# Weights requested and split earlier at the start of the stages of a four-layer trunk

**Profiler page.** How to read it: one execution, slowest core, us unless ns; L and a number is a source line. 1 busy time by engine, 2 the same in 40 slices (tenths; PEclk the granted TensorE clock), 3 DMA queues, 4 the chain that set the end, 5 groups by cost and what they waited for, 6 DMA issues and landing times. The chain is left out here.

```text
span 3235.8 us, 73791 instructions
## 1 busy us (share of the span) xinstructions
PE 3000.1 (93%) x30684; PEld 2799.9 (87%) x30684; DVE 1855.9 (57%) x3389; ACT 1316.1 (41%) x2335; POOL 76.5 (2%) x140
## 2 busy tenths in 40 slices
PE   6989899999999898699999889999989898899998
PEld 5875579999999788599999889999979755899997
DVE  4346557636577665666365666636543466576364
ACT  3235544424365333244233684423322355443232
POOL 0001100000000000000000000000000011000000
PEclk9999999999999899799999989999989999999999
DMA  6543414232322001323223222322266343142222
GB/s 195 194 128 128 154 47 151 81 112 83 86 80 85 25 2 47 118 98 141 99 86 83 94 66 99 136 96 94 78 159 202 112 151 131 48 161 88 95 83 79
DMA packets 151729, 339.46 MB, mean 105 GB/s; under 512 B 58628, under 2 KB 84868, under 8 KB 139028
## 3 DMA queue, kind: packets, MB, share of 16 engines
q1 hardware_dynamic: 142484, 296.04, 28.4%
q0 software_dynamic: 7424, 37.76, 3.3%
q10 hardware_dynamic: 1536, 1.60, 0.2%
HBM read 318.40 MB, written 32.12 MB: 108 GB/s over the span
## 5 line engine op out<-in xcount | busy, mean ns | idle before, releaser
L629 ACT ACTIVATE ffn_pre_sb<-all_ps 128x520 f32<-128x520 f32 x168 | 101.8, 606 | 568.0 <-PE all_ps L547 287.5
L267 PE MATMUL all_ps<-all_x_hi_sb,all_first_hi_sb 128*128 128x260 f32 x1328 | 287.4, 298 | 44.7 <-DVE all_first_lo_sb L361 17.2
L693 DVE SCALAR_TENSOR_TENSOR ffn_conv_sb<-ffn_pre_sb,ffn_conv_w_sb,ffn_conv_sb 128x512 f32<-128x512 f32 x176 | 132.2, 751 | 312.0 <-ACT ffn_conv_sb L631 312.0
L547 PE MATMUL all_ps<-all_x_hi_sb,ffn_w_hi_sb 128*128 128x260 f32 x1408 | 283.9, 283 | 2.5 <-DVE all_x_lo_sb L255 2.5
L547 PE MATMUL all_ps<-all_x_hi_sb,ffn_w_lo_sb 128*128 128x260 f32 x1408 | 283.1, 282 | 0.0
L547 PE MATMUL all_ps<-all_x_lo_sb,ffn_w_hi_sb 128*128 128x260 f32 x1408 | 281.8, 281 | 0.0
L267 PE MATMUL all_ps<-all_x_lo_sb,all_first_hi_sb 128*128 128x260 f32 x1328 | 272.1, 287 | 1.8 <-issue 1.8
L267 PE MATMUL all_ps<-all_x_hi_sb,all_first_lo_sb 128*128 128x260 f32 x1328 | 272.2, 287 | 0.0
L547 PE MATMUL all_ps<-all_x_hi_sb,all_first_hi_sb 128*128 128x260 f32 x1280 | 260.5, 285 | 11.6 <-DVE all_first_lo_sb L668 8.5
L267 PEld LDWEIGHTS all_ps<-all_x_hi_sb,all_first_hi_sb 128*128 128x128 f32 x1328 | 211.3, 194 | 58.9 <-issue 27.5
L547 PE MATMUL all_ps<-all_x_hi_sb,all_first_lo_sb 128*128 128x260 f32 x1280 | 259.4, 284 | 0.0
(11 more groups left out here) (528 smaller groups left out, 6867.1 us busy)
## 6 DMA issues: line engine op xcount, KB each, us to landing
ffn_raw_sb<-ffn_w_in SPq DMA_DIRECT2D x44, 1024.0 KB, 4.8
all_first_raw_sb<-ffn_w_in SPq DMA_DIRECT2D x40, 1024.0 KB, 4.8
nsa_ring_sb<-sel_pages SPq DMA_DIRECT2D x152, 128.0 KB, 2.5
nsab_page_slot_sb<-cmp_pages SPq DMA_DIRECT2D x64, 256.0 KB
all_xn_t_sb<-cmp_pages SPq DMA_DIRECT2D x64, 256.0 KB
all_first_raw_sb<-nsa_w_in SPq DMA_DIRECT2D x28, 512.0 KB, 6.0
all_first_raw_sb<-ffn_w_out SPq DMA_DIRECT2D x16, 768.0 KB, 4.2
ffn_raw_sb<-ffn_w_out SPq DMA_DIRECT2D x16, 768.0 KB, 4.2
```

What stands on the lines that cost most here:

```text
L267: mm = pe.matmul(out(h), w, x[:, h * H:(h + 1) * H], start=start and k == 0, stop=stop and k == 2)
L547: mm = pe.matmul(psf[:, bank + h, 0:H], wp[w[0]][:, w[1]:w[1] + P], xp[:, h * H:(h + 1) * H], start=start and k == 0, stop=stop and k == 2)
L629: act.activation(pre[:, s, vg, 2:2 + N].rearrange("p (h n) -> p h n", h=2), src, ACT.Copy)
L693: own.did(dve.scalar_tensor_tensor(y[:, 0:T], x[:, 1:1 + T], w[1], y[:, 0:T], ALU.mult, ALU.add))
```

**Starting point.**

| | before |
|---|---|
| median of 3 runs | 3235.5 us (3232.04 to 3236.49) |
| the profiled execution's own time | 3237.6 us |
| its span | 3235.8 us |
| mean granted TensorE clock | 0.972 |
| TensorE matmul busy | 3000.1 us (93%) |
| VectorE busy | 1855.9 us (57%) |
| ScalarE busy | 1316.1 us (41%) |
| data read and written | 318.40 MB and 32.12 MB |

**Task.**

```python
for li in range(DEPTH):
    hn = rmsnorm(x, norm_mix_g[li])
    ...                      # kind 0: nsa_call(j, hn); kind 1: gdn_mixer(hn, ...); kind 2: lru_mixer(hn, ...)
    x = x + y
    y, fb = conv_ffn(rmsnorm(x, norm_ffn_g[li]), ffn_conv[li], ffn_w_in[li], ffn_conv_w[li], ffn_w_out[li])
    x = x + y
return rmsnorm(x, norm_final_g), ...

def lru_mixer(h, ...):
    gate, xb = jnp.split(h @ w_in, 2, axis=-1)
    xc, new_buf = causal_conv(xb, conv_buf, conv_w)
    ...
    log_a = -LRU_C * r * jax.nn.softplus(-lam)     # r: a sigmoid of xc times w_ga
    a = jnp.exp(log_a)
    ...
```

**Patch.** In attention (both layers) the loads of units 2 and 3 are issued before the page table, and each later unit's load takes the place of the one before it in the order. In the recurrent stage unit 3 is split among the normalized activations (ScalarE) and right after them (VectorE), and the decay rates move behind the first convolution and the low part of unit 4. In the load stage the first piece of x is issued before the gains, the square root's table is loaded at the start, four casts to bfloat16 move into the first attention stage, and unused constants go. In the feed-forward stage ScalarE splits the second tile's weights before the first normalized activation tile, not after it.

```diff
 # load stage
-        ahead = Ahead(sc, g, g.norm_g[:, 0, :], lambda act, m: act.wait_ge(x_in[m // 2], 16))
+        ahead = Ahead(sc, g, g.norm_g[:, 0, :], lambda act, m: act.wait_ge(x_in[m // 2], 16), False)
-            sp.dma_start(g.norm_g[:], d["norm_g"]).then_inc(gains_in, 16)
             for c in range(4):
                 sp.dma_start(g.xt[:, 2 * c:2 * c + 2], d["x_t"][:, 2 * c:2 * c + 2]).then_inc(x_in[c], 16)
+                if c == 0:
+                    sp.dma_start(g.norm_g[:], d["norm_g"]).then_inc(gains_in, 16)
...
             sp.wait_ge(loaded, 16)
+            sp.wait_ge(turned, 64)
...
             act.wait_ge(made, 1)
+            act.activation(g.unused[:, 0:1], g.eps[:, 0:1], ACT.Sqrt)
             act.wait_ge(gains_in, 16)
...
-            dve.wait_ge(loaded, 16)
-            dve.tensor_copy(g.ident16[:, 0, :], g.ident)
...                                        # four casts, now in the first attention stage behind w.rest(dve, 4)
 # Ahead.act
-        if m == KT - 2:
+        if m == KT - 2 and self.table_late:
             act.activation(g.unused[:, 0:1], g.eps[:, 0:1], ACT.Sqrt)
 # feed-forward stage, ScalarE
-            norm.lead(act, 0)
             split(0, 1, 2 * KT * P, c=1)
-            for kt in range(1, KT):
+            for kt in range(KT):
                 norm.lead(act, kt)
 # recurrent stage, ScalarE
             for kt in range(KT):
                 norm.lead(act, kt)
+                if kt == KT - 2:
+                    act.wait_ge(projected, 1)
+                    w_in.lead(act, 3)
...
-            act.wait_ge(abs_done, 1)
-            act.activation(rtmp[:, 1, :], rtmp[:, 0, :], ACT.Exp, scale=-1.0).then_inc(exp_done, 1)
...
-            w_in.lead(act, 3)
+            act.wait_ge(projected, 2)
+            w_in.lead(act, 4)
             act.wait_ge(scaled, 2)
             act.activation(g.unused[:, 0:1], g.eps[:, 0:1], ACT.Copy).then_inc(copied, 1)
-            w_in.lead(act, 4)
+            act.wait_ge(abs_done, 1)
+            act.activation(rtmp[:, 1, :], rtmp[:, 0, :], ACT.Exp, scale=-1.0).then_inc(exp_done, 1)
 # recurrent stage, VectorE
             norm.dve(dve, between)
+            w_in.rest(dve, 3)
             norm.scale(dve, 1, raw[:, 0, :]).then_inc(scaled, 1)
...
-            dve.wait_ge(exp_done, 1)
-            log1p_of(own, dve, rate[:, 0, :], rtmp[:, 1, :], (rtmp[:, 2, :], rtmp[:, 3, :]))
...
+            def rates():
+                dve.wait_ge(exp_done, 1)
+                log1p_of(own, dve, rate[:, 0, :], rtmp[:, 1, :], (rtmp[:, 2, :], rtmp[:, 3, :]))
...
-                w_in.rest(dve, 2 * n + 3)
+                if n >= 1:
+                    w_in.rest(dve, 2 * n + 3)
                 w_in.rest(dve, 2 * n + 4)
                 if n >= 1:
                     recur(n - 1)
+                else:
+                    rates()
 # attention projections, sync queue
+            w_load(2)
+            w_load(3)
             sp.dma_start(v.table[:], d["page_table"]).then_inc(v.table_in, 16)
             for u in range(1, 22):
-                if u > 1:
-                    w_load(u)
+                if 3 <= u < 21:
+                    w_load(u + 1)
```

More of the change, by code:

```diff
@@ L50 @@
 CONST_PARTS = [("ident", 128), ("ones", 128), ("neg_upper", 128), ("strict_t", 128), ("same16", 128),
-               ("pair16", 128), ("pair32", 128), ("pair64", 128), ("causal", 128), ("rope_swap", 128),
-               ("four_sum", 128), ("cmp_mask", 4 * PCMP), ("cmp_any", 4), ("new_mask", B), ("block_no", 16)]
+               ("pair16", 128), ("pair32", 128), ("causal", 128),
+               ("four_sum", 128), ("cmp_mask", 4 * PCMP), ("cmp_any", 4), ("block_no", 16)]
 CONST_AT, _at = {}, 0
@@ L110, with __init__ @@
 class Ahead:
-    def __init__(self, sc, g, gain, added):
-        self.g, self.gain, self.added = g, gain, added
+    def __init__(self, sc, g, gain, added, table_late=True):
+        self.g, self.gain, self.added, self.table_late = g, gain, added, table_late
         self.hi, self.lo = g.parts
@@ L378, in load_stage @@
         sc = Scope(nc, ctx, "load")
-        other = sc.sb("other_half", [P, 2, P])
         ones = sc.sb("ones", [P, P])
@@ L400, in _ @@
                     a = CONST_AT[name][0]
-                    sp.dma_start(other[here, k, :], d["consts"][there, a:a + P]).then_inc(turned, 16)
+                    sp.dma_start(g.other[here, k, :], d["consts"][there, a:a + P]).then_inc(turned, 16)
             sp.wait_ge(loaded, 16)
+            sp.wait_ge(turned, 64)
         @block.tensor
@@ L419, in _ @@
             dve.memset(g.eps[:], EPS)
-            dve.memset(g.bias_one[:], 1.0)
             dve.memset(ones[:], 1.0).then_inc(made, 1)
@@ L1023, in _ @@
             dve.scalar_tensor_tensor(rtmp[:, 0, :], lam, -1.0, lam, ALU.mult, ALU.max).then_inc(abs_done, 1)
-            dve.wait_ge(exp_done, 1)
-            log1p_of(own, dve, rate[:, 0, :], rtmp[:, 1, :], (rtmp[:, 2, :], rtmp[:, 3, :]))
[L1026 to L1032, removed]
+            def rates():
+                dve.wait_ge(exp_done, 1)
+                log1p_of(own, dve, rate[:, 0, :], rtmp[:, 1, :], (rtmp[:, 2, :], rtmp[:, 3, :]))
+                own.did(dve.tensor_scalar(rtmp[:, 0, :], lam, -1.0, 0.0, ALU.mult, ALU.max))
+                own.settle()
+                own.did(dve.tensor_tensor(rate[:, 0, :], rate[:, 0, :], rtmp[:, 0, :], ALU.add))
+                own.settle()
+                own.did(dve.tensor_scalar(rate[:, 1, :], rate[:, 0, :], -8.0, None, ALU.mult))
+                own.settle()
+                dve.tensor_scalar(rate[:, 0, :], rate[:, 0, :], 4.0, None, ALU.mult).then_inc(rate_done, 1)
             def recur(n):
@@ L2491, in _ @@
             w.rest(dve, 4)
+            if layer == 0:
+                for k, (plain, half) in enumerate(((g.ident, g.ident16), (g.causal, g.causal16))):
+                    dve.tensor_copy(half[:, 0, :], plain)
+                    dve.tensor_copy(half[:, 1, :], g.other[:, k, :])
             dve.wait_ge(small_in, 32)
@@ L3178, in trunk_program @@
         g.eps = sc.sb("eps", [P, 1])
-        g.bias_one = sc.sb("bias_one", [P, 1])
         g.ident16 = sc.sb("ident16", [P, 2, P], BF16)
         g.causal16 = sc.sb("causal16", [P, 2, P], BF16)
[L3182 to L3185, removed]
+        g.other = sc.sb("other_half", [P, 2, P])
+        g.ident, g.ones, g.neg_upper, g.strict_t, g.same16, g.pair16, g.pair32 = [
+            const(g, n) for n in ("ident", "ones", "neg_upper", "strict_t", "same16", "pair16", "pair32")]
+        g.causal, g.four_sum, g.cmp_mask, g.cmp_any, g.block_no = [
+            const(g, n) for n in ("causal", "four_sum", "cmp_mask", "cmp_any", "block_no")]
         first = [nsa_first(d, 0), gdn_first(d), lru_first(d), nsa_first(d, 1), None]
```

**Predicted.** TensorE's order of matmuls was taken to bound the kernel, with only waits at stage starts to win. Attention 14, recurrence 6, load stage 3 and feed-forward 2 us sum to 25 us less: 3210.5 us, range 3200 to 3221.

**After the run.** The edit saved 1.4% of the run time.

The changed kernel took 3188.18 us (median of 4 runs, 3184.95 to 3193.11) against 3235.99 us before (3232.04 to 3236.87): a ratio of 0.9856, 95% interval 0.9838 to 0.9874, or some 47 us less (41 to 52). The profiled execution spans 3183.4 us against 3235.8 us, so the traces differ by 52.4 us.

The account below looks back on a forecast made before the run.

Parts of the forecast that it names:

- Feed-forward, forecast 2 us: Feed-forward: four waits of about 2.1 us for second tile's low part shrink, high part starting one copy earlier; 2 us.
- Attention, forecast 14 us: Both attention layers: units 2 and 3 land before needed, part of the wait returns at unit 4; 7 us per layer.
- The slower end that was feared: Attention: weights in front delay pages and compression weights, some 15 us per layer, VectorE's backlog eats other gains: 3245; slower 0.02.
- Recurrence, forecast 6 us: Recurrent stage: the 8.5 us wait for unit 3's low part goes, but unit 5 is delayed; 6 us gained.
- the counter-effect: Recurrent stage: the moved work stays on VectorE and delays unit 5, so 6 us is counted from the 8.5 us wait.
- Load stage, forecast 3 us: Load stage: one 1.28 us table load falls into x's wait, another leaves ScalarE's chain, x earlier, casts gone; 3 us.

**Why the prediction was wrong.**

The forecast was 25 us less and the kernel took 47 us less: direction and places were right, the sizes too small. **The main cause of the gain is that at the starts of the attention, recurrent and feed-forward stages the split weights are there sooner: TensorE's three kinds of waits for them and for normalized tiles fell from 42.2 us (17.2, 16.5 and 8.5) to 21.7 (16.5, 1.2 and 4.0), and with less half clock behind such waits the same matmuls took 22 us less of TensorE's busy time in these stages.** Each part made alone gave its share: the feed-forward order 11 us, attention's loads 18, the recurrent order 12 (by the ratios), 41 together; with the 2.9 us that the load stage lost in the trace that is 44, within the interval of 41 to 52.

- *Feed-forward, forecast 2 us: the step that failed most.* It held that the split of the second tile's weights would start one ScalarE copy (0.64 us) earlier per layer. With that part alone the split started 3.0 us earlier and the four stages lost 12.8 us. The copy ahead of the split had itself stood 2.33 us for TensorE, and the split stood behind it; VectorE then idled 1.89 us for the split, and everything behind it in VectorE's order, the third tile's low part among it, was late by that much. With the split first, the third tile starts 2.0 us earlier per layer (23.6 against 25.6 us behind the norm, second layer), 8 us in four. The other 4.8 us are clock: with the 2.12 us wait the granted clock fell to half behind it in three layers of four (0.53 over 3.4 us in the second), with 1.0 us it stayed at 1.00. Busy matmuls that shortened the idling to 1.2 us without bringing the data sooner gave back 4.6 us.
- *Attention, forecast 14 us: right in mechanism, too small.* The loads alone gave 9.2 and 9.4 us in the two layers, 18.6 in all, where 7 per layer were counted for one unit's matmuls and some slow ones behind an idle stretch. It was foreseen that unit 4 would inherit the place behind the 10 to 13 us issue of the compression weights, and it did: in the changed kernel one wait of 6.6 us and one of 9.9 us are left. What the count missed is that TensorE already waited for unit 4 before, 3.65 and 4.58 us. With the loads alone these became 4.98 and 7.30 us, so little came back, while the waits at unit 2 (5.20 and 2.30 us in layer 0) were all but gone: idling at units 2 to 4 fell by 11.7 us, and TensorE's busy time in the two stages by 7.1. The slower end that was feared, TensorE waiting some 15 us per layer for pages and compression weights, did not come: in the changed kernel it waited once for a page, 1.1 us.
- *Recurrence, forecast 6 us: the counter-effect was not there.* The forecast took some 2.5 us off because VectorE's work would only be moved and make unit 5 late. The wait of 8.5 us fell to 0.6, as said, but the low part of unit 5 was not late: VectorE has it done by 1792.4 in the changed kernel's timeline and TensorE begins unit 5 only at 1794.6. With this part alone the stage lost 10.7 us: 8.0 by unit 3's earlier start, 1.2 by the clock behind it, and 1.5 in the output projection, where a wait of 2.11 us became 0.96 and the half clock behind it did not come. Kept busy through the unmoved wait, TensorE kept a granted clock of 1.00 behind it (0.72 without), which gave 1.3 us there; the same 1.5 us in the output projection came too, though nothing was added there.
- *Load stage, forecast 3 us: right in size.* One of two table loads of 1.28 us went and the other lies ahead of the data; the stage lost 2.9 us. No run made this part alone, so what the earlier x and the moved casts gave of it is not shown.
- *The clock was left out as a term of its own.* The forecast had it in attention alone. Busy work in the waits of the old kernel, which orders no data sooner, made it 6 to 13 us faster. In the feed-forward and recurrent stages, where the waits that it filled ended as before, it gave 4.6 and 2.9 us: that much of the old kernel's time hung on the clock and not on the data.
- *Not settled.* The gated delta rule's stage, which the change does not touch, took 513.5 us before and 509.8 after. It was 510.2 us with attention's loads alone and 513.0, 513.1 and 514.5 us with the feed-forward order alone, the recurrent order alone and the busy work. The granted clock was 0.94 in the changed kernel and with attention's loads alone, and 0.93 in the others. Layer 0's attention after is also 4.9 us shorter than with its loads alone, with a clock of 0.99 against 0.97 behind its first 80 us. These 8 to 9 us of the traced 52.4 follow the clock; what moves it in code that is the same was not tried, and the medians hold less of it (47).

**What to carry to other kernels.**

A wait of an engine is priced by where it stands in the other engines' orders: move one copy, and ask which engine idled for what stood behind it, not how long the copy is. On TensorE add the clock: here a wait of 2.1 us cost another 1.5 us of slow matmuls behind it in three layers of four. And where transfers are issued in program order, bringing some forward hands their old place to the next one, so look at which unit now waits there.

**What the runs showed of the hardware.**

- Short waits brought the half clock: of the four like waits of 2.1 us at the third tile of the feed-forward stages in the kernel before, three were followed by it, and so were three of four with attention's loads alone and with the recurrent change alone; eight of 1.0 us (the changed kernel and the one with the feed-forward order alone) and four of 1.2 us (with the busy work) were not. The one of 2.12 us that went free was the first layer's in the kernel before (granted clock 1.00 behind it), and the last layer's with the recurrent change alone. So the length of the wait does not decide it alone.
- Half clock ahead of a wait for data cost nothing: at the start of the recurrent stage's output projection the granted clock was 0.76 in one kernel and 0.54 in another, and TensorE took 12.3 us from there to its next wait's end in both.
- The drop can come behind the wait, when TensorE is busy again: pairs of 0.40 us from 1424.89, of 0.64 from 1425.92. The Trainium skill, in "TensorE: Matmul & The Clock Gate", section "What's actually happening", says that the array's clock is halved or passed in full by how busy TensorE has lately been; this trace agrees, with granted clocks of 0.53 behind a wait of 2.12 us and 1.00 when unread matmuls ahead of it left 1.18 us of idling.
